# Two layer norms with their sums taken relative to an early mean, and partly on GpSimd

### What does this kernel compute?

```python
def layer_norm(x, g, b):
    xf = x.astype(jnp.float32)
    mu = jnp.mean(xf, -1, keepdims=True)
    var = jnp.mean(jnp.square(xf - mu), -1, keepdims=True)
    return ((xf - mu) * lax.rsqrt(var + LN_EPS) * g + b).astype(x.dtype)
...
    mixed = jax.nn.sigmoid(g_ssm) * ssm_out + jax.nn.sigmoid(g_attn) * attn_out
    x = layer_norm(DEEPNORM_ALPHA * x + mixed @ w_out, ln1_g, ln1_b)
    hid = jnp.square(jax.nn.relu(x @ w_up))
    x = layer_norm(DEEPNORM_ALPHA * x + hid @ w_down, ln2_g, ln2_b)
```

### What does the change do?

After output tile 4 a mean of tiles 0 to 3 is taken by one matmul. Tiles 0 to 4 are centred on it, and for tiles 5 to 7 it is subtracted from ALPHA times the residual before the output tile is added. ScalarE squares each tile as it comes. GpSimd adds up the rest (tiles 4, 5, 6) and the squares (tiles 0 to 6) in eight dependent adds; tiles 0 to 3 have a sum of zero over the channels after centring, so they need none. Behind the last output tile TensorE sums the added tiles and tile 7, and the added squares and the square of tile 7; VectorE takes the mean m, m squared and the mean square less m squared, which is the variance. VectorE subtracts m from tiles 0 and 1, GpSimd from tiles 2 to 7. ScalarE applies gain and bias to six tiles, VectorE to tiles 2 and 5. The squares lie in the buffer of the gates.

```diff
@@ -98,7 +98,11 @@
 O_GATE, O_ATT, O_SSM, O_OUT, O_UP = 0, 2 * KT, 3 * KT, 4 * KT, 5 * KT
 O_DOWN = O_UP + UPT
 OBANKS = 5
-CENTRE = ((0, 1), (1, 2), (2, 4), (4, 6), (6, 8))
+FIRST = 4
+ADDED = 14
+CENTRE = ((0, 2), (2, 4), (4, 5))
+BY_VECTOR = (2, 5)
+BY_SCALAR = tuple(n for n in range(KT) if n not in BY_VECTOR)


 C_ID, C_TRI, C_KEEP, C_FAR, C_ONE, C_LIVE, C_ROW = 0, 128, 256, 384, 512, 640, 650
@@ -235,13 +239,13 @@
         diag = cut(work, 3072, 2 * GROUPS, 128)
         res = cut(work, 0, KT, W)
         mix = cut(work, KT * W, KT, W)
-        sqs = mix
         tmp = cut(work, 2 * KT * W, 2, W)
         nrm = cut(work, 2 * KT * W + 2 * W, 4, W)
         racc = xown[:, 0, :]
         carry = small[:, 60:62]
         hid = cut(late, 0, UPT, W)
         gT = cut(late, UPT * W, 2 * KT, W)
+        sqs = gT[:, 0:KT, :]
         more = [cut(late, (UPT + 2 * KT) * W + KT * 128 * n, KT, 128) for n in range(MORE)]

         s_x = [sem(f"s_x{k}") for k in range(KT)]
@@ -322,7 +326,9 @@

         def normed(l, n):

-            return (s_ln_odd if n % 2 else s_ln_even), KT // 2 * l + n // 2 + 1
+            if n in BY_VECTOR:
+                return s_ln_odd, len(BY_VECTOR) * l + BY_VECTOR.index(n) + 1
+            return s_ln_even, len(BY_SCALAR) * l + BY_SCALAR.index(n) + 1

         @block.sync
         def _(sp):
@@ -744,27 +750,28 @@
             for n in range(KT):
                 out_units(O_SSM + n, [U_SSM + 2 * n, U_SSM + 2 * n + 1], hT)

-            def mean(l, o):
-
-                pe.wait_ge(s_acc, 5 * l + 5)
-                mm(PS[:, 6, 0:W], ones, racc, start=True, stop=False)
-                for n in (KT - 2, KT - 1):
+            def sums(l, o, n):
+
+                total, squares = PS[:, 6, 256:256 + W], PS[:, 7, 0:W]
+                if n == FIRST:
+                    pe.wait_ge(s_acc, ADDED * l + 3)
+                    if l:
+                        pe.wait_ge(s_rstd, 5)
+                    mm(PS[:, 6, 0:W], ones, racc, start=True, stop=True).then_inc(s_mean, 1)
+                if n == KT - 1:
+                    pe.wait_ge(s_acc, ADDED * l + 10)
+                    mm(total, ones, racc, start=True, stop=False)
+                    pe.wait_ge(s_acc, ADDED * l + 11)
+                    mm(squares, ones, sqs[:, 0, :], start=True, stop=False)
                     pe.wait_ge(*evacuated(o + n))
-                    op = mm(PS[:, 6, 0:W], ones, res[:, n, :], start=False, stop=(n == KT - 1))
-                op.then_inc(s_mean, 1)
-
-            def variance(l):
-                for c, (lo, hi) in enumerate(CENTRE):
-                    pe.wait_ge(s_sqs, len(CENTRE) * l + c + 1)
-                    for n in range(lo, hi):
-                        op = mm(PS[:, 7, 0:W], ones, sqs[:, n, :], start=(n == 0), stop=(n == KT - 1))
-                op.then_inc(s_var, 1)
+                    mm(total, ones, res[:, n, :], start=False, stop=True).then_inc(s_mean, 1)
+                    pe.wait_ge(s_sqs, 6 * l + 6)
+                    mm(squares, ones, sqs[:, n, :], start=False, stop=True).then_inc(s_var, 1)

             pe.wait_ge(s_rmsq, 1)
             for n in range(KT):
                 out_units(O_OUT + n, [U_OUT + n], mix, (lambda i: (s_mix, i + 1)) if n == 0 else None)
-            mean(0, O_OUT)
-            variance(0)
+                sums(0, O_OUT, n)
             for n in range(KT):

                 mm(PS[:, 5, 0:W], ones, sqs[:, n, :], start=True, stop=True)
@@ -773,8 +780,7 @@
             for n in range(KT):
                 out_units(O_DOWN + n, [U_DOWN + 4 * n + p for p in range(4)], hid,
                           (lambda i: (s_hid, i + 1)) if n == 0 else None)
-            mean(1, O_DOWN)
-            variance(1)
+                sums(1, O_DOWN, n)

         @block.scalar
         def _(act):
@@ -1046,23 +1052,26 @@
             act.wait_ge(s_rms, 1)
             fn(nrm[:, 0, :], PS[:, 6, 0:W], ACT.Sqrt, bias=small[:, 0:1], scale=1.0 / D_INNER).then_inc(s_rmsq, 1)

-            def norm_tail(l):
+            def norm_tail(l, o):
                 for c, (lo, hi) in enumerate(CENTRE):
-                    act.wait_ge(s_ctr, len(CENTRE) * l + c + 1)
+                    act.wait_ge(s_ctr, 7 * l + c + 1)
                     fn(sqs[:, lo:hi, :], res[:, lo:hi, :], ACT.Square).then_inc(s_sqs, 1)
-                act.wait_ge(s_var, l + 1)
-                fn(nrm[:, 2, :], PS[:, 7, 0:W], ACT.Sqrt, bias=small[:, 0:1], scale=1.0 / D).then_inc(s_std, 1)
-                for n in range(0, KT, 2):
+                for n in range(KT - 3, KT):
+                    act.wait_ge(*evacuated(o + n))
+                    fn(sqs[:, n, :], res[:, n, :], ACT.Square).then_inc(s_sqs, 1)
+                act.wait_ge(s_rstd, 5 * l + 4)
+                fn(nrm[:, 2, :], nrm[:, 2, :], ACT.Sqrt, bias=small[:, 0:1]).then_inc(s_std, 1)
+                for n in BY_SCALAR:
                     act.wait_ge(s_nd, KT * l + n + 1)
                     g, b = lnp[:, 2 * l, n:n + 1], lnp[:, 2 * l + 1, n:n + 1]
                     fn(res[:, n, :], res[:, n, :], ACT.Identity, bias=b, scale=g).then_inc(s_ln_even, 1)

-            norm_tail(0)
+            norm_tail(0, O_OUT)

             for n in range(UPT):
                 act.wait_ge(s_unit, U_UP + n + 1)
                 fn(hid[:, n, :], PS[:, (O_UP + n) % OBANKS, 0:W], ACT.Relu).then_inc(s_uev, 1)
-            norm_tail(1)
+            norm_tail(1, O_DOWN)

         @block.vector
         def _(dve):
@@ -1380,34 +1389,52 @@
                 if n >= 2:
                     dve.wait_ge(s_mix, n - 1)
                 tt(tmp[:, n % 2, :], bank(O_SSM + n, U_SSM + 2 * n + 2), gT[:, n, :], ALU.mult).then_inc(s_bev, 1)
-            for n in range(KT):
-                stt(res[:, n, :], xo[:, n, 4:CW], ALPHA, bank(O_OUT + n, U_OUT + n + 1), ALU.mult, ALU.add).then_inc(s_bev, 1)
-
-            def norm(l):
-                dve.wait_ge(s_mean, l + 1)
-                ts(nrm[:, 0, :], PS[:, 6, 0:W], 1.0 / D, None, ALU.mult).then_inc(s_rstd, 1)
-                dve.wait_ge(s_rstd, 2 * l + 1)
+            def residual(l, x, out, done):
+
+                for n in range(FIRST + 1):
+                    stt(res[:, n, :], x(n), ALPHA, out(n), ALU.mult, ALU.add).then_inc(done, 1)
+                dve.wait_ge(s_mean, 2 * l + 1)
+                ts(nrm[:, 0, :], PS[:, 6, 0:W], 1.0 / (128 * FIRST), None, ALU.mult).then_inc(s_rstd, 1)
+                dve.wait_ge(s_rstd, 5 * l + 1)
+                dve.wait_ge(*evacuated((O_DOWN if l else O_OUT) + FIRST))
                 for lo, hi in CENTRE:
                     tt(res[:, lo:hi, :], res[:, lo:hi, :], nrm[:, 0:1, :].to_broadcast([128, hi - lo, W]),
                        ALU.subtract).then_inc(s_ctr, 1)
+                for n in range(FIRST + 1, KT):
+                    stt(res[:, n, :], x(n), ALPHA, nrm[:, 0, :], ALU.mult, ALU.subtract).then_inc(s_ctr, 1)
+                for n in range(FIRST + 1, KT):
+                    dve.wait_ge(s_ctr, 7 * l + n - 1)
+                    tt(res[:, n, :], res[:, n, :], out(n), ALU.add).then_inc(done, 1)
+
+            def norm(l):
+                dve.wait_ge(s_mean, 2 * l + 2)
+                ts(nrm[:, 0, :], PS[:, 6, 256:256 + W], 1.0 / D, None, ALU.mult).then_inc(s_rstd, 1)
+                dve.wait_ge(s_rstd, 5 * l + 2)
+                tt(nrm[:, 1, :], nrm[:, 0, :], nrm[:, 0, :], ALU.mult).then_inc(s_rstd, 1)
+                dve.wait_ge(s_rstd, 5 * l + 3)
+                dve.wait_ge(s_var, l + 1)
+                stt(nrm[:, 2, :], PS[:, 7, 0:W], 1.0 / D, nrm[:, 1, :], ALU.mult, ALU.subtract).then_inc(s_rstd, 1)
+                tt(res[:, 0:2, :], res[:, 0:2, :], nrm[:, 0:1, :].to_broadcast([128, 2, W]), ALU.subtract).then_inc(s_ctr, 1)
                 dve.wait_ge(s_std, l + 1)
                 v.reciprocal(nrm[:, 3, :], nrm[:, 2, :]).then_inc(s_rstd, 1)
-                dve.wait_ge(s_rstd, 2 * l + 2)
-                dve.wait_ge(s_sqs, len(CENTRE) * (l + 1))
+                dve.wait_ge(s_rstd, 5 * l + 5)
+                dve.wait_ge(s_ctr, 7 * l + 7)
+
                 def scale_shift(n):
                     dve.wait_ge(s_nd, KT * l + n + 1)
                     ts(res[:, n, :], res[:, n, :], lnp[:, 2 * l, n:n + 1], lnp[:, 2 * l + 1, n:n + 1], ALU.mult,
                        ALU.add).then_inc(s_ln_odd, 1)

                 for n in range(KT):
+                    if n in (2, 4, 6):
+                        dve.wait_ge(s_acc, ADDED * l + 11 + n // 2)
                     tt(res[:, n, :], res[:, n, :], nrm[:, 3, :], ALU.mult).then_inc(s_nd, 1)
-                    if n >= 2 and n % 2 == 0:
+                    if n - 1 in BY_VECTOR:
                         scale_shift(n - 1)
-                scale_shift(KT - 1)
-
+
+            residual(0, lambda n: xo[:, n, 4:CW], lambda n: bank(O_OUT + n, U_OUT + n + 1), s_bev)
             norm(0)
-            for n in range(KT):
-                stt(res[:, n, :], res[:, n, :], ALPHA, bank(O_DOWN + n, U_DOWN + 4 * n + 4), ALU.mult, ALU.add).then_inc(s_dev, 1)
```

(45 more changed lines are left out.)

### What did one profiled run look like?

How to read it: one execution, slowest core, us unless ns; L and a number is a source line. 1 busy time by engine, 2 the same in 40 slices (tenths; PEclk the granted TensorE clock), 3 DMA queues, 4 the chain that set the end, 5 groups by cost and what they waited for, 6 DMA issues and landing times.

```text
span 684.2 us, 12835 instructions; the slowest of 8 cores (677.8 to 684.2 us)
## 1 busy us (share of the span) xinstructions
PE 665.4 (97%) x5314; PEld 640.9 (94%) x5314; DVE 326.0 (48%) x528; ACT 324.9 (47%) x531; POOL 199.0 (29%) x309
## 2 busy tenths in 40 slices
PE   7999899999999999999999999999999999999995
PEld 6799789999899999999999999999999989999994
DVE  2447342135878777777777877764020130000003
ACT  3454603215787878798877778775200021110002
POOL 0035203413323444354344445354101102220000
PEclk9999999999999999999999999999999999999999
DMA  8742732325222221122322222139999959999910
GB/s 197 250 161 78 222 127 73 98 62 166 74 74 81 82 81 46 49 78 80 83 79 77 82 81 72 42 95 307 338 320 323 302 174 290 295 295 294 292 47 31
DMA packets 36121, 102.65 MB, mean 150 GB/s; under 512 B 4928, under 2 KB 12512, under 8 KB 36064
## 3 DMA queue, kind: packets, MB, share of 16 engines
q1 hardware_dynamic: 29344, 94.47, 44.9%
q0 software_dynamic: 2112, 5.27, 2.6%
q10 hardware_dynamic: 4608, 2.10, 1.1%
HBM read 98.83 MB, written 2.99 MB: 149 GB/s over the span
## 4 chain that ended last, share of the span: by engine, by line
PE 90%; DVE 3%; ACT 3%; DMA 2%; issue 1%; SPq 1%; another core or an unknown queue 0%; ACTq 0%
PE PS L714 29%; PE PS L390 13%; PE PS L391 12%; PE PS L392 12%; PE PS L419 6%; PE PS L425 5%; PE PS L645 4%; PE PS L612 2%; PE PS L629 2%; DMA work<-x 2%; ACT work L782 1%; DVE xs L1095 1%; PE PS L760 1%; PE PS L534 1%; PE PS L590 1%
## 5 line engine op out<-in xcount | busy, mean ns | idle before, releaser
L390 PE MATMUL PS<-xh,wh 128*128 128x342 f32 x552 | 182.8, 331 | 0.3 <-ACT raw L804 0.3
L391 PE MATMUL PS<-xl,wh 128*128 128x342 f32 x552 | 176.7, 320 | 0.0
L392 PE MATMUL PS<-xh,wl 128*128 128x342 f32 x552 | 176.1, 319 | 0.0
L782 ACT ACTIVATE work<-work 128x1024 f32<-128x1024 f32 (+4 forms) x83 | 75.2, 913 | 131.9 <-DVE work L1391 109.6
L390 PEld LDWEIGHTS PS<-xh,wh 128*128 128x128 f32 x552 | 104.4, 189 | 5.1 <-issue 3.7
L391 PEld LDWEIGHTS PS<-xl,wh 128*128 128x128 f32 x552 | 104.5, 189 | 0.0
L392 PEld LDWEIGHTS PS<-xh,wl 128*128 128x128 f32 x552 | 104.2, 189 | 0.0
L1095 DVE SCALAR_TENSOR_TENSOR xs<-raw,convp_sb,xs 128x1028 f32<-128x1028 f32 x60 | 82.6, 1376 | 2.6 <-ACT xs L782 1.0
L419 PE MATMUL PS<-xo,ring 128*128 128x129 f32 (+1 forms) x448 | 55.7, 281 | 0.0
L1410 DVE SCALAR_TENSOR_TENSOR work<-work,PS 128x129 f32<-128x129 f32 x8 | 2.3, 290 | 111.1 <-PE PS L714 111.1
L419 PEld LDWEIGHTS PS<-xo,ring 128*128 128x128 f32 x448 | 53.7, 196 | 0.4 <-issue 0.4
(11 more groups left out here) (214 smaller groups left out, 1125.3 us busy)
## 6 DMA issues: line engine op xcount, KB each, us to landing
ring<-w SPq DMA_DIRECT2D x92, 512.0 KB, 5.4
late<-w SPq DMA_DIRECT2D x72, 512.0 KB, 5.8
work<-x SPq DMA_DIRECT2D x4, 513.0 KB, 11.4
big<-x SPq DMA_DIRECT2D x4, 513.0 KB, 14.6
big<-cum_scr SPq DMA_DIRECT2D x16, 128.0 KB, 2.9
kT_v<-h ACTq DMA_DIRECT2D x16, 64.0 KB, 2.8
hl<-hlast POOLq DMA_DIRECT2D x16, 64.0 KB, 3.6
hd<-kT_v ACTq DMA_DIRECT2D x16, 64.0 KB, 3.0
```

The lines of the kernel that those rows point to most:

```text
L390: mm(out, w_hi, hi, start=start, stop=False)
L391: mm(out, w_hi, lo, start=False, stop=False)
L392: return mm(out, w_lo, hi, start=False, stop=stop)
L782: return nc.scalar.activation(out, in_, f, **kw)
```

### How fast was the old version?

| | before |
|---|---|
| median of three runs | 687.45 us (686.17 to 687.47) |
| the profiled execution: its time | 685.96 us |
| its span, slowest core | 684.2 us (cores 677.8 to 684.2) |
| TensorE matmul busy | 665.4 us (97%) |
| VectorE busy | 326.0 us (48%) |
| ScalarE busy | 324.9 us (47%) |
| GpSimd busy | 199.0 us (29%) |
| chain that ended last, by engine | PE 90%, DVE 3%, ACT 3%, DMA 2% |

### Faster or slower?

The edit hardly moved the run time (-0.42%).

The change made the kernel faster: 684.44 us median of 11 runs (681.85 at the lowest), the kernel before 686.97 beside it, ratio 0.9958 with a 95% interval of 0.9942 to 0.9973, so 1.9 to 4.0 us less.

A forecast was written before the change was run, and what follows sets the result against it. TensorE was taken to bound the kernel, except inside the two layer norms, where it waits for a serial chain. Gains of 2.4 and 1.4 us sum to 3.8, less 0.4 kept back: 684.1 us, range 682.8 to 685.9.

The forecast's parts named there:

- What leaves the chain: Both norms: five subtractions, five squares and eight matmuls leave the serial chain; two matmuls through the reciprocal stay behind.
- The last norm: Last norm: the reciprocal comes near 675.0 us instead of 677.53, scaling 0.1 slower; gain 2.4 us.
- The first norm: First norm: the reciprocal ends near 4.1 us after the last output matmul instead of 5.76; gain 1.4 us.
- The early mean: First norm: the mean taken early adds one matmul of 0.22 us.
- The adds on GpSimd: First norm: eight dependent adds of 0.43 to 0.48 us end about 1.2 after the last output matmul; TensorE waits.
- Scaling: Last norm, behind the reciprocal: ScalarE takes six tiles of about 0.42 us instead of four, plus 0.1 us.
- The amount kept back: Both norms together: 0.4 us held back from the summed gain for GpSimd's centring beside a busy VectorE.
- The other side: Both norms: GpSimd slows beside VectorE, centrings 1.65 us, adds twice their time, ending at 689.0; slower by over 0.2%: 0.04.

The follow-up runs named there:

- second comparison: The changed kernel run again without an edit, against the kernel before on the same chip: 683.26 us against 686.89, ratio 0.9952.
- even and odd split: The whole change, but gain and bias applied as in the kernel before, even tiles on ScalarE and odd ones on VectorE: ratio 0.9967.

### Why was the prediction right, and where its terms were off?

The forecast was 684.1 us (682.8 to 685.9), faster; measured were 684.44 and, in a second comparison, 683.26. The main cause is the shorter serial chain behind the last output tile of each norm. It starts with VectorE's add of the last output tile, tile 7, to the residual stream (the residual add). From the start of that add to the end of the reciprocal it took 5.54 us in both norms before, and takes 4.22 in the first and 3.25 in the last. With the first norm changed alone the first tile of the up projection was evicted 1.31 us earlier (7.72 us behind that add instead of 9.03), and with the last norm changed alone the last compute, which only the last store follows, came 2.28 us earlier (6.17 instead of 8.45). The cores' mean span fell by 1.2 and 1.9 us in these two runs (standard errors 0.2 and 0.3). The new sums are only part of it: with the whole change but VectorE in place of GpSimd subtracting the rest of the mean from tiles 2 to 7, the first norm gained 0.06 us up to that eviction, on the two cores at full clock, and the last 1.02 up to the last compute.

- **What leaves the chain.** It was forecast that subtractions, squares and most matmuls leave it, and that only two matmuls, mean, square, variance, root and reciprocal stay behind the last add. The timeline shows just that in the last norm. In the first, GpSimd's adds stand in the chain too.
- **The last norm, 2.4 us forecast.** 2.28 were measured up to the last compute. The chain from the start of the residual add to the start of the reciprocal was put at about 2.05 us and took 2.29. Of it the add and the matmuls, by counting matmuls of 0.22, were put at about 0.75; they took 0.87, as before, and a matmul whose input had just arrived took 0.49 us from start to end. Mean, square, variance and root were put at 1.3 and took 1.42.
- **The first norm, 1.4 us forecast net of its early mean.** It gave 1.31 less 0.29 for the early mean, so 1.0, the largest miss of the sum. The old chain had been read from 551.1 us, where the record of the mean's first matmul starts, to 556.88, as 5.76; from the residual add it is 5.54. The new chain, put at 4.1, took 4.2.
- **The early mean.** A single matmul was priced at 0.22 us, in the first norm only. In the first norm it cost 0.29 (from the residual add of tile 4 to that of tile 6 it is 3.86 us instead of 3.57). It is also in the down projection, and there the stretch between the norms grew from 112.59 to 112.88 us, 0.29 again. This second one is the term that was left out.
- **The adds on GpSimd.** It was forecast that in the first norm they end about 1.2 us after the last output matmul, and that TensorE waits for them. The last add ended at 550.09, 1.1 us after, and TensorE stood idle 0.64 us for the sum ahead of it. By this the mean starts 1.83 us behind the residual add and in the last norm 0.87, which is the whole difference between the two new chains (4.22 and 3.25). In the last norm, with 7.15 us for an output tile, they were long done.
- **Scaling, 0.1 us slower forecast.** From the end of the reciprocal to the last compute it was 2.91 before and 2.92 after. Putting the even and odd split back cost 0.11.
- **The amount kept back, 0.4 us.** It stood for GpSimd's centring beside VectorE. That cost next to nothing: each two-tile step took 0.80 us, and in the last norm the three ended before their tiles were wanted. The amount made up for about half of the 0.8 us by which the sum was too high (3.8 forecast; 1.31 and 2.28 less twice 0.29 make 3.0). That is luck: it was kept for a cost that did not come, and it hid others.
- **The other side, 689.0 us, if GpSimd slowed to 1.65 us for a step and to twice its time for an add.** It did not come: 0.80 and 0.42 us. What did bear on the sign is who centres. With all tiles centred on VectorE the last compute came 1.26 us later than with the change, and the first up tile 1.25 later on the cores whose clock held; the gain of the first norm would be gone.

In the first profile of the change only 0.78 us of the last norm's 2.28 reached the end of the span. In the mean of the cores the wait for the last store was 2.67 us (1.86 before), and issuing it took 0.94 us (0.41 before), up to 2.16 on one core. The same kernel, profiled again, had 1.65 and 0.49 and ended 9.12 us behind the last residual add. On one chip, the kernel with only the first norm changed ended 11.11 us behind that add and the one with only the last norm changed 9.04, so there 2.07 of the 2.28 reached the end. The long tail was thus no steady cost of the change. The ratio of 0.9952 with which the second comparison came out is 3.3 us, with an interval of 1.8 to 4.8, and the 3.0 us of the chains lie in it. What makes the last store land late in one execution and not in another stays open, and so does whether the chip has a part in it.

### What carries over to other kernels?

In a reduction that ends a stage, move the sums of all tiles but the last ahead of the last one, and count what is left link by link from the last input to the last dependent value; the new chains came out within 0.25 us of that count here. Move the work that then stands behind it as well: without GpSimd's centring more than half of the gain was lost. Price the early work too, wherever it is done: a 0.29 us matmul on a saturated TensorE is paid in full, twice. When a short gap on TensorE is filled in patches by waits for single tiles, look at the granted clock behind it before calling 1 us of delay only 1 us.

### What did the runs show of the hardware that was not expected?

- **The clock can fall in a gap of this size.** With VectorE centring all tiles, TensorE waited 1.42 us before the first unit of the up projection and again 0.44 us and less within it, and that unit's tile came 1.25 us later; with the change it waited 1.54 us once. On six of eight cores the clock then went from 2.4 to 1.2 GHz for about 3.4 us, costing 1.2 to 1.4 us more; on two cores with the same waits it held at 1.00. With the change it held on every core. The Trainium skill, "TensorE: Matmul & The Clock Gate", section "What's actually happening", has two levels of this clock, and engine activity as what releases the full one. The trace agrees: windows of whole microseconds in that stretch show 0.50 and 1.00, with other values only where the clock changes.
- **VectorE is slower beside a GpSimd step.** VectorE's subtraction from two tiles took 0.42 us when GpSimd was idle and 0.63 with GpSimd centring beside it. The Trainium skill, "SBUF — State Buffer", section "Who interferes with whom", says that a VectorE instruction with two SBUF inputs contends with a GpSimd instruction that reads SBUF. The trace agrees: on one core GpSimd's first step is on record from 554.48 for 0.84 us and VectorE's subtraction from 554.97 for 0.64. That VectorE waits for the whole of GpSimd's step is not shown: 554.48 plus 0.84 plus 0.42 is 555.74, and VectorE's ended at 555.61. It fell in the shadow of the square root, and the reciprocal came no later (4.21 us with and without it). The lines beside each other:

```profile
554.48 0.84 POOL L1585 TENSOR_TENSOR work<-work 128x258 f32<-128x258 f32 x1 [1.18 <-DVE work L1411]
554.97 0.64 DVE L1417 TENSOR_TENSOR work<-work 128x258 f32<-128x258 f32 x1
```

and with GpSimd idle, in the kernel in which VectorE centres all tiles:

```profile
553.85 0.42 DVE L1417 TENSOR_TENSOR work<-work 128x258 f32<-128x258 f32 x1
```

- **The end of the last store varies by more than the effect of a norm.** For one and the same kernel the wait for it was 1.4 to 4.6 us over the cores of one execution and 1.5 to 1.8 in another, where the last norm's whole gain is 2.28.
